# Two hybrid layers: gate tiles and output halves placed between small products, two score products moved ahead of the convolution's end, and a new order on VectorE and ScalarE

**Profile.** The page is one execution under the profiler, slowest core; times in us unless marked ns, Lnnn a source line. Parts: engine busy times, 40 slices in busy tenths (PEclk is TensorE's granted clock), DMA queues, the critical chain, the costliest instruction groups (busy, mean ns, idle before and its releaser), DMA issues.

```text
span 1455.1 us, 35611 instructions
## 1 busy us (share of the span) xinstructions
PE 1091.8 (75%) x15890; PEld 783.8 (54%) x15890; DVE 343.9 (24%) x993; ACT 216.2 (15%) x598; POOL 68.8 (5%) x120
## 2 busy tenths in 40 slices
PE   7999999999999889875665566566566565656665
PEld 4785588645886658654443444444444444444443
DVE  2563246321673451111101111111111111111111
ACT  1172017200342011100000000000000000000000
POOL 1100010000112100000000000000000000000000
PEclk9999999999999899989888988888988888888898
DMA  9752235134110299999999999999999999999997
GB/s 290 246 185 71 90 122 198 59 116 133 58 59 4 76 430 400 426 431 430 431 430 429 431 431 430 430 431 430 429 431 431 430 430 431 430 430 431 430 429 314
DMA packets 69028, 463.39 MB, mean 318 GB/s; under 512 B 14789, under 2 KB 18278, under 8 KB 44390
## 3 DMA queue, kind: packets, MB, share of 16 engines
q1 hardware_dynamic: 64784, 459.77, 76.4%
q10 hardware_dynamic: 4182, 2.71, 0.7%
HBM read 461.41 MB, written 1.05 MB: 318 GB/s over the span
## 4 chain that ended last, share of the span: by engine, by line
DMA 53%; PE 9%; issue 1%; DVE 0%; ACT 0%; SPq 0%; POOLq 0%; DVEq 0%; POOL 0%
DMA weight_slots<-in_exp_w_down_dram 53%; PE bank L2377 4%; PE bank L2368 2%; PE bank L2360 1%; PE bank L2394 1%; PE bank L2342 0%; PE bank L2328 0%; ACT work_region L2298 0%; SPq L2212 0%; DVE normed_features L2499 0%; PE bank L2348 0%; DVE tokens L2577 0%; POOLq L2252 0%; DVE tokens L2562 0%; DVE tokens L2559 0%
## 5 line engine op out<-in xcount | busy, mean ns | idle before, releaser
L2368 PE MATMUL bank<-weight_slots,work_region 128*32 128x128 f32 x5120 | 188.3, 309 | 121.0 <-DMA weight_slots<-in_exp_w_up_dram 98.8
L2368 PEld LDWEIGHTS bank<-weight_slots,work_region 128*32 128x32 f32 x5120 | 162.2, 124 | 148.4 <-DMA weight_slots<-in_exp_w_up_dram 109.1
L2377 PE MATMUL bank<-weight_slots,work_region 128*32 128x256 f32 x1376 | 110.7, 476 | 86.0 <-DMA weight_slots<-in_exp_w_down_dram 86.0
L2368 PE MATMUL bank<-work_region 128*32 128x128 f32 x2560 | 92.0, 304 | 61.4 <-DMA work_region<-in_exp_w_up_dram 50.7
L2377 PEld LDWEIGHTS bank<-weight_slots,work_region 128*32 128x32 f32 x1376 | 58.4, 131 | 125.6 <-issue 86.7
L2368 PEld LDWEIGHTS bank<-work_region 128*32 128x32 f32 x2560 | 79.1, 123 | 75.1 <-DMA work_region<-in_exp_w_up_dram 55.8
L2298 ACT COPY work_region<-bank 128x256 f32<-128x256 f32 x64 | 23.8, 372 | 596.0 <-PE bank L2377 596.0
L2534 DVE TENSOR_SCALAR work_region<-work_region 128x128 f32<-128x128 f32 x128 | 38.5, 344 | 276.7 <-PE bank L2385 276.7
L542 PE MATMUL bank<-weight_slots,normed_features 128*128 128x512 f32 (+2 forms) x288 | 101.4, 509 | 1.9 <-DVE normed_features L813 1.9
L2377 PE MATMUL bank<-work_region 128*32 128x256 f32 x672 | 58.5, 503 | 45.1 <-DMA work_region<-in_exp_w_down_dram 42.8
L2545 DVE TENSOR_TENSOR work_region<-work_region,bank 128x128 f32<-128x128 f32 x64 | 23.9, 373 | 282.3 <-PE bank L2368 282.3
(11 more groups left out here) (439 smaller groups left out, 1235.4 us busy)
## 6 DMA issues: line engine op xcount, KB each, us to landing
weight_slots<-in_exp_w_up_dram SPq DMA_DIRECT2D x43, 2048.0 KB, 40.7
weight_slots<-in_exp_w_down_dram SPq DMA_DIRECT2D x43, 2048.0 KB, 40.5
weight_slots<-in_exp_w_gate_dram SPq DMA_DIRECT2D x43, 2048.0 KB, 41.5
work_region<-in_exp_w_gate_dram SPq DMA_DIRECT2D x21, 2048.0 KB, 41.5
work_region<-in_exp_w_up_dram SPq DMA_DIRECT2D x21, 2048.0 KB, 40.9
work_region<-in_exp_w_down_dram SPq DMA_DIRECT2D x21, 2048.0 KB, 40.4
weight_slots<-in_w_in_dram SPq DMA_DIRECT2D x16, 2048.0 KB, 10.3
weight_slots<-in_w_out_dram SPq DMA_DIRECT2D x6, 2048.0 KB, 8.0
```

Of the source, the lines that this page charges most:

```text
L2368: mm = nc.tensor.matmul(B[bank][BLK * j:BLK * (j + 1), 0:P], x[:, c], w[u][:, c, j * P:(j + 1) * P], start=c == 0, stop=c == KC - 1, tile_ ...
L2377: mm = nc.tensor.matmul(B[7][BLK * j:BLK * (j + 1), 0:256], hidt[u][:, BLK * k:BLK * (k + 1)], w_down[u][:, k, j * 256:(j + 1) * 256], sta ...
```

**Starting point.**

| | before |
|---|---|
| time, median of 3 | 1456.0 us |
| profiled execution: its time, its span | 1457.52 us, 1455.1 us |
| TensorE matmul busy | 1091.8 us (75%) |
| VectorE, ScalarE busy | 343.9 us (24%), 216.2 us (15%) |
| matmul busy at 60 to 80, 80 to 100, 100 to 120, 120 to 140 us | 17.65, 18.91, 18.59, 20.00 us |
| granted clock in the same stretches | 0.91, 1.00, 1.00, 1.00 |
| matmul busy of 10 us from 215, 225, 265 us (layer 1) | 7.74, 9.59, 8.58 us |
| ScalarE's exponentials of score step 3 in layer 0, first start to last start | 113.79 to 117.64 us |
| share of DMA into the experts' weight slots in the chain that ended last | 53% |

**Task.**

```python
h = rms_norm(x, norm_g)
p = h @ w_in                      # rg_x, rg_gate | q, kc, vc, ks, vs, kw, vw, nsa_gate, branch gates
u = causal_depthwise_conv(rg_x)   # 4 taps
r, i = sigmoid(u @ w_r + b_r), sigmoid(u @ w_i + b_i)      # block diagonal, 64x64
a = exp(-8 * r * softplus(-lam))
y_rg = scan(a, sqrt(1 - a**2) * i * u) * silu(rg_gate)
# attention: scores, causal mask, softmax, weighted values for window and selected keys,
# and over 15 compressed blocks (a small two-layer net makes their keys and values)
y_nsa = (sum of branch outputs, each times its gate) * silu(nsa_gate)
x = x + concat(y_rg, y_nsa) @ w_out
```

**Patch.** The four tiles of the RG gate become separate pieces: tiles 0 and 1 stand around the second group of recurrence gates, tiles 2 and 3 between probability transposes and weighted values. Both first score steps stand ahead of the wait for the convolution, behind the compressed net's second product. The first `nsa_gate` moves ahead of `turn_p(4)`; `out_of_rg(0, 0)` is split around `turn_p(8)`; `out_of_rg(0, 1)` moves behind `weigh(10)`. VectorE takes the RG gate halves, mask 2 and the first output scaling earlier, and the scans and their products later, behind the compressed scores' shift; step 3's mask comes behind the first `nsa_gate`. ScalarE takes the RG gate tanh earlier and step 3's exponentials behind `take_p(7)` and the copies of `pct`. No operation is added or removed.

```diff
@@ -473,40 +473,40 @@
                 nc.scalar.activation(tc, compressed_hidden, ACT.Tanh, scale=0.5).then_inc(S["comp1_tanh"], 1)
                 gate(1, ti, S["ti_ready"])
                 take_p(0)
+                rg_gate(0)
                 act.wait_ge(S["c_ready"], 2)
                 act.wait_ge(S["tr_ready"], was("tr_ready") + CT)
                 for i in range(CT):
                     nc.scalar.activation(aa[:, i], tr[:, i], ACT.Exp, bias=lam[:, 11, i:i + 1], scale=lam[:, 11, i:i + 1])\
                         .then_inc(S["aa_ready"], 1)
+                take_p(1)
                 exps(1)
-                rg_gate(0)
-                take_p(1)
+                take_p(2)
                 act.wait_ge(S["kc_transposed"], was("kc_transposed") + 1)
                 for g in range(NG):
                     r = slice(64 * g, 64 * g + 64)
                     nc.scalar.copy(kct[r, g, 0:NB], B[1][r, 256:256 + NB]).then_inc(S["kct_ready"], 1)
-                take_p(2)
                 act.wait_ge(S["aa_ready"], was("aa_ready") + CT)
                 for i in range(CT):
                     nc.scalar.activation(tr[:, i], tr[:, i], ACT.Tanh, bias=lam[:, 10, i:i + 1], scale=lam[:, 10, i:i + 1])\
                         .then_inc(S["th_ready"], 1)
                 take_p(3)
+                rg_gate(1)
                 act.wait_ge(S["uq_in"], was("uq_in") + 1)
                 nc.scalar.activation(tr, tr, ACT.Sqrt, scale=0.25).then_inc(S["uq_ready"], 1)
                 exps(2)
-                rg_gate(1)
                 take_p(4)
                 for m in range(MT):
                     act.wait_ge(S["cmp_shifted"], was("cmp_shifted") + m + 1)
                     nc.scalar.activation(cs[:, m], cs[:, m], ACT.Exp, scale=SCALE).then_inc(S["cmp_exp"], 1)
                 take_p(5)
-                exps(3)
                 nsa_gate(0)
                 take_p(6)
+                take_p(7)
                 act.wait_ge(S["pc_transposed"], was("pc_transposed") + MT)
                 for m in range(MT):
                     nc.scalar.copy(pct[:, m], B[1][:, (1 - m) * 256:(2 - m) * 256].rearrange("p (g t) -> p g t", g=NG)).then_inc(S["pct_ready"], 1)
-                take_p(7)
+                exps(3)
                 nsa_gate(1)
                 for k in range(8, 12):
                     take_p(k)
@@ -625,10 +625,10 @@
                     if i % 2:
                         mm.then_inc(S["lru_gates_done"], 1)
 
-                def rg_gate(b):
-                    for i in (2 * b, 2 * b + 1):
-                        mm = features(B[0][:, i % 2 * T:(i % 2 + 1) * T], chunk(RGG_S, 512), slice(i * P, (i + 1) * P))
-                    mm.then_inc(S["rgg_done"], 1)
+                def rg_tile(i):
+                    mm = features(B[0][:, i % 2 * T:(i % 2 + 1) * T], chunk(RGG_S, 512), slice(i * P, (i + 1) * P))
+                    if i % 2:
+                        mm.then_inc(S["rgg_done"], 1)
 
                 def nsa_gate(m):
                     tokens(m, B[0][:, :], chunk(NSAG_S, 512), slice(0, 512)).then_inc(S["nsag_done"], 1)
@@ -669,8 +669,8 @@
                         mm = nc.tensor.matmul(B[1][:, g * 256:(g + 1) * 256], pct[:, m, g], vbd[:, g], start=True, stop=True)
                     mm.then_inc(S["cmp_out"], 1)
 
-                def out_of_rg(m, h):
-                    for k in range(CT):
+                def out_of_rg(m, h, some=range(CT)):
+                    for k in some:
                         nc.tensor.matmul(B[4 + 2 * m + h][:, :], cv[:, k, m * P:(m + 1) * P], w_out_c[h][:, k, :], start=k == 0, stop=False)
 
                 def out_of_nsa(m, h):
@@ -685,45 +685,47 @@
                                                 yb[:, m, 2 * k:2 * k + 2].rearrange("p h d -> p (h d)"), ident)
                     t.then_inc(S["yb_transposed"], 1)
 
-                pe.wait_ge(S["qkt_ready"], was("qkt_ready") + 2)
-                score(0)
                 pe.wait_ge(mem["w1_loaded"][1], weights)
                 for q in range(4):
                     mm = compress(1, q)
                 mm.then_inc(S["comp1_made"], 1)
+                pe.wait_ge(S["qkt_ready"], was("qkt_ready") + 2)
+                score(0)
+                pe.wait_ge(S["qkt_ready"], was("qkt_ready") + 4)
+                score(1)
                 pe.wait_ge(mem["small_in"], weights * 9)
                 pe.wait_ge(S["cv_ready"], was("cv_ready") + CT)
                 for i in range(CT):
                     lru_gate(0, i)
                 fold_compressed()
-                pe.wait_ge(S["qkt_ready"], was("qkt_ready") + 4)
-                score(1)
+                pe.wait_ge(loaded[RGG_S], weights)
+                rg_tile(0)
                 pe.wait_ge(S["tr_ready"], was("tr_ready") + CT)
                 for i in range(CT):
                     lru_gate(1, i)
+                rg_tile(1)
+                pe.wait_ge(S["ti_ready"], was("ti_ready") + CT)
+                turn_p(0)
                 pe.wait_ge(S["hid_ready"], was("hid_ready") + 1)
                 for v in range(2):
                     for g in range(NG):
                         mm = nc.tensor.matmul(B[1][0:NB, (v * NG + g) * HD:(v * NG + g + 1) * HD], hc[:, v, g * NB:(g + 1) * NB], w2[:, v],
                                               start=True, stop=True)
                 mm.then_inc(S["comp2_done"], 1)
-                pe.wait_ge(S["ti_ready"], was("ti_ready") + CT)
-                turn_p(0)
-                pe.wait_ge(loaded[RGG_S], weights)
-                rg_gate(0)
                 turn_p(1)
                 weigh(0)
+                pe.wait_ge(S["masked"], was("masked") + 2)
+                score(2)
+                pe.wait_ge(S["sgr_ready"], was("sgr_ready") + 1)
+                rg_tile(2)
+                turn_p(2)
+                weigh(1)
                 pe.wait_ge(S["kc_ready"], was("kc_ready") + 1)
                 pe.wait_ge(S["vbd_ready"], was("vbd_ready") + 1)
                 nc.tensor.transpose(B[1][:, 256:256 + NB], kc[0:NB].rearrange("p g d -> p (g d)"), ident[0:NB, 0:NB])\
                     .then_inc(S["kc_transposed"], 1)
-                turn_p(2)
-                weigh(1)
-                pe.wait_ge(S["masked"], was("masked") + 2)
-                score(2)
                 turn_p(3)
-                pe.wait_ge(S["sgr_ready"], was("sgr_ready") + 1)
-                rg_gate(1)
+                rg_tile(3)
                 weigh(2)
                 weigh(3)
                 pe.wait_ge(S["kct_ready"], was("kct_ready") + NG)
@@ -732,43 +734,44 @@
                         at = (m * HPG + j) * NG * 16
                         mm = nc.tensor.matmul(B[1][:, at:at + NG * 16], qt[:, m, j], kct.rearrange("p g b -> p (g b)"), start=True, stop=True)
                 mm.then_inc(S["cmp_scores"], 1)
+                pe.wait_ge(loaded[NSAG_S], second)
+                pe.wait_ge(S["sgr_ready"], was("sgr_ready") + 2)
+                nsa_gate(0)
                 turn_p(4)
                 pe.wait_ge(S["masked"], was("masked") + 3)
                 score(3)
                 turn_p(5)
                 weigh(4)
-                pe.wait_ge(loaded[NSAG_S], second)
-                pe.wait_ge(S["sgr_ready"], was("sgr_ready") + 2)
-                nsa_gate(0)
                 turn_p(6)
                 weigh(5)
+                turn_p(7)
+                weigh(6)
                 for m in range(MT):
                     pe.wait_ge(S["pc_ready"], was("pc_ready") + m + 1)
                     for g in range(NG):
                         t = nc.tensor.transpose(B[1][:, (1 - m) * 256 + g * P:(1 - m) * 256 + (g + 1) * P], pc[:, m, g], ident)
                     t.then_inc(S["pc_transposed"], 1)
-                turn_p(7)
-                weigh(6)
                 pe.wait_ge(S["sgn_ready"], was("sgn_ready") + 1)
                 nsa_gate(1)
                 weigh(7)
                 pe.wait_ge(S["pct_ready"], was("pct_ready") + 2)
                 compressed_out(0)
-                turn_p(8)
                 pe.wait_ge(S["masked"], was("masked") + 4)
                 pe.wait_ge(S["ya_ready"], was("ya_ready") + CT)
                 for h in range(2):
                     pe.wait_ge(loaded[WO_S[h]], second)
-                out_of_rg(0, 0)
+                out_of_rg(0, 0, range(0, 2))
+                turn_p(8)
+                out_of_rg(0, 0, range(2, CT))
                 turn_p(9)
                 weigh(8)
                 pe.wait_ge(S["o_taken"], was("o_taken") + 3)
                 compressed_out(1)
                 turn_p(10)
                 weigh(9)
-                out_of_rg(0, 1)
                 turn_p(11)
                 weigh(10)
+                out_of_rg(0, 1)
                 weigh(11)
                 pe.wait_ge(S["sgn_ready"], was("sgn_ready") + 2)
                 turn_yb(0)
@@ -940,23 +944,17 @@
                 V.tensor_tensor(kbn[:, :, 0:8], kn[:, :, 8:16], es[:, :, 0:8], ALU.mult)
```

(25 more changed lines are left out.)

**Predicted.** TensorE's own list was taken to bound the layers, its idle time being what can be won: 6.8 us of waits + 0.7 for the clock - 1.5 for new waits = 6 us less, giving 1450 us, range 1444 to 1457.

**Effect.** Change in run time: -0.62%.

The kernel after the change takes 1450.86 us (median of 11 runs, 1447.2 to 1454.71), the kernel before 1459.83 us (11 runs beside them, 1453.87 to 1463.33). The ratio is 0.9938 with an interval of 0.9926 to 0.9951: about 9.0 us less, between 7 and 11 us.

What follows compares the result with a forecast made beforehand.

Steps and rivals of the forecast that it cites:

- The second score step lies in the wait for the convolution, 1.2 us per layer: TensorE, ahead of the first recurrence gates: 1.19 us of score work moves into the 1.96 us wait, winning 1.2 us per layer.
- The tiles fill the short waits, 1.2 us in layer 0 and 0.4 in layer 1: TensorE, behind the convolution wait: gate tiles fill short waits such as 0.57 us before the first probability transpose, in layer 0.
- 0.7 us come back from the clock: First recurrence gates, 3.23 and 2.37 us against 1.99 at full clock: less idle time perhaps returns 0.7 of 1.6 us.
- The 1.41 us wait goes, since the last score step's exponentials no longer hold ScalarE: TensorE, ahead of a later transpose: 1.41 us goes, also because compressed-probability transposes move behind two more small pieces.
- New waits take 1.5 us: Tile 2 waits for VectorE's product and the first exponentials stand behind more on ScalarE; 1.5 us taken off the gain.
- All of it reaches the end: Whole kernel: the 6 us reaches the end, as the fixed-length weight stream at 430 GB/s starts only behind layers and mixer.
- The feared hold-up of transposes behind the moved exponentials: Both layers: step 3's exponentials, about 4.4 us, delay the next transposes; 3.8 + 3.0 us and some given back, 1460 us.

**Why the prediction was right.**

I said 1450 us, and it is 1450.9 us. That the number was hit so closely is luck: it was worked out from 1456.0 us, the median of 3 runs, and 11 runs of the kernel before gave 1459.8 us, 3.8 us more; the gain was summed up as 6 us and measured as 9.0, 3 us more. The two errors cancel. Direction, path and places were right. The terms for the clock and for the gate tiles in layer 1 were too small, and the one for new waits was too large.

The main cause: TensorE, which sets the length of the layers, waits less (8.9 us in the two layers before, 3.3 us after) and did not fall to its lower clock there. From the first recurrence products to the second probability transpose a layer took 16.17 and 15.31 us before and 12.25 us after; from there to the compressed output 38.9 us before and 37.6 after. That is 9.6 us in two layers, and nothing else in them moved.

- *The second score step lies in the wait for the convolution, 1.2 us per layer:* right in size, 1.20 us, but only together with the rest of the change. With both score steps moved ahead of the wait and nothing else, the kernel took 1460.5 us against 1460.3 before; TensorE then waited 0.57, 1.43 and 0.57 us for ScalarE's chain of tanh and exponentials and for VectorE. With everything changed but the scores it was 3.2 us faster than before. What makes the moved work count is most likely the two tiles of the RG gate, about 7 us of products that wait for nothing of this chain; they were never moved without the rest.
- *The tiles fill the short waits, 1.2 us in layer 0 and 0.4 in layer 1:* too small for layer 1. There the products ran at half clock and covered the waits. In a profile of the same order without the lower clock, layer 1 waited 0.98 and 0.57 us at these places. With everything changed but the scores the stretch took 13.45 us where the clock stayed up, against 14.91 in the old order: 1.46 us. With no fall of the clock on either side, the score step and the tiles give 14.91 - 12.25 = 2.66 us per layer.
- *0.7 us come back from the clock:* this is the term that was mis-sized. Against the 14.91 us without a fall, the fall cost the first stretch 1.26 and 0.40 us in one profile of the kernel before, and 1.33 and 0.55 in a second: 1.7 and 1.9 us per execution. It did not come in the one profile of the kernel after, nor with the scans and output halves put back. That less idle time prevents it is not shown. Right behind the wait for the convolution the clock fell in 6 of 8 layers with the long wait and in none of 6 with the shorter one. But in one of these 6, with only the scores moved, it fell 8 us later in the same stretch and cost 1.7 us, and with the wait filled by useless products it fell 29 us later, behind 15 us without a gap, and cost 1.7 us too. Some of these 1.7 us of the gain may be chance.
- *The 1.41 us wait goes, since the last score step's exponentials no longer hold ScalarE:* right, and shown. With only these exponentials moved behind the copies of two more transposes in the kernel before, the late stretch was 1.6 us shorter in each layer. The whole change gets 1.3 us, so the rest of its late reordering costs 0.3 us.
- *New waits take 1.5 us:* too large. The one new wait is 0.22 us per layer, ahead of the second transpose; with the 0.3 us just named, in which TensorE waits for nothing, it makes 1.0 us.
- *All of it reaches the end:* right within 2 us. In the two profiles the second block started 11.3 us earlier (1.7 of them won ahead of everything that was changed), the work behind its router 10.3 us, and the kernel ended 9.6 us earlier.

The sum again, with the measured terms: 2 × 2.66 + 1.7 for the clock + 2 × 1.3 = 9.6 us. The 14.91 us only divide the 7.0 us of the first stretch into order and clock; that the sum closes is no check of them. The feared hold-up of transposes behind the moved exponentials did not come: in the kernel after, the exponentials start from 114.26 to 117.72 us, and the transposes that need them came at 123.66.

The reordered scans and the output halves were no part of the gain in the layers: with both put back all stretches stayed the same within 0.02 us. That kernel took 1452.4 us, 0.9957 of before against 0.9938 for the whole change, with intervals that overlap; in its profile the extra time lies ahead of the changed stretches and in the second block, which is the same in both. In the output part TensorE had no gap before either (14.03 us before, 14.04 after).

**What to carry to other kernels.**

Here work moved into a wait only counted once the engine had something else to do until the next release of the chain that bounded it; look for the second wait before counting the first. Work that waits for nothing can be cut into pieces and laid into the gaps of such a chain. A long batch on an engine that also serves short copies is worth trying behind the copies: moving one call brought 1.6 us per layer, the late part of the whole change 1.3. And an idle time read at a low clock is too small: slow products hide waits that come back at full clock (0.41 us of them in one layer against 0.98 and 0.57).

**What the runs showed of the hardware.**

The fall of TensorE's clock is not fixed by the order of work: with the same order and the same wait of 1.95 us, the first recurrence products took 1.97 us in layer 0 and 2.86 us in layer 1 of one execution (everything changed but the scores), and 3.38 and 1.97 us in one of another kernel (only the exponentials moved).

Nor does it need a wait: with the wait filled by useless products, the granted clock was 0.50 from 106 to 108 us, after 15 us in which TensorE was busy without a gap. In each fall in the layers the weight stream ran at 384 to 402 GB/s while the granted clock was 0.50; it ran at 385 to 409 GB/s from 68 to 76 us of the kernel after, where the clock stayed up. Whether it has a share in the falls, no run tests.

The first projection of the kernel, which no kernel here changed, also differs from execution to execution. The same 32 instructions, after almost the same wait, in the profiles of after, of before, and of before again:

```profile
14.04 13.97 PE L542 MATMUL bank<-weight_slots,normed_features 128*128 128x512 f32 x32 [1.82 <-DVE normed_features L816]
```

```profile
14.09 15.67 PE L542 MATMUL bank<-weight_slots,normed_features 128*128 128x512 f32 x32 [1.92 <-DVE normed_features L813]
```

```profile
14.16 16.93 PE L542 MATMUL bank<-weight_slots,normed_features 128*128 128x512 f32 x32 [1.99 <-DVE normed_features L813]
```

In the second one the granted clock was 0.50 from 16 to 18 us. In the third it reads 1.00 from 14 to 20 us, though 9 of these products ran there against 17 in the first; that this was the clock too is taken from the lengths and not shown. That is a spread of 3 us ahead of the change, a third of the whole gain, so a single pair of spans says little about a change of this size; stretches between the same two pieces of work agreed to 0.03 us wherever the order was the same and the clock was full.
